# Three of the last eight x tiles side by side instead of two, a fourth accumulation bank, two more raw weight places

### What is the reference?

```python
h = rms_norm(x, attn_norm)
qkv, z, a, b, xb, yb, gate_gdn, gate_lru = split(h @ w_in)      # 3072, 1024, 8, 8, 1024, 1024, 2048, 2048 columns
q, k, v = split(silu(causal_conv(qkv)))                         # q, k L2-normalised per head
o_gdn = rms_norm(gated_delta(q, k, v, a, b), gdn_norm) * silu(z)
xc = causal_conv(xb) + bias
r, i = sigmoid(xc @ w_gate_a + ..), sigmoid(xc @ w_gate_x + ..) # block-diagonal, 8 blocks of 128
o_lru = scan(exp(-c*r*..), sqrt(..) * i * xc) * gelu(yb)
merged = sigmoid(gate_gdn) * (o_gdn @ w_branch_gdn) + sigmoid(gate_lru) * (o_lru @ w_branch_lru)
x = x + merged @ w_out
x = x + relu(rms_norm(x, mlp_norm) @ w_up)**2 @ w_down
out = rms_norm(x, final_norm)
```

### Which lines change?

The last three x tiles (x5, x6, x7) go side by side through the channel blocks instead of the last two, with g0 spread among them and half of g7 beside x4; half an own tile of g less lies ahead of the end of the wide tiles, and the same half more behind it. A fourth bank for tiles is taken from the two banks of the small products, which now share one. w_raw has 14 places instead of 12. The room comes from a token mask of one column per 64 tokens, one own_sum buffer instead of two before the o tiles, and g_bc lying over prod_b; that adds waits around both. The front of a unit forms the diagonal and the decayed product per head, in 4 + 4 instructions in place of 4 over all heads. In the delta rule's plan `invert` of step 2 now stands before `apply` of step 1. The first l tile waits for each head of the LRU by itself, and the LRU's weight loads are issued two steps later.

```diff
-RAW, SPLIT, LOOK = 12, 2, 1
+RAW, SPLIT, LOOK = 14, 2, 1
-TILE_BANKS = (0, 1, 6)
+TILE_BANKS = (0, 1, 6, 3)
-NORM_BANKS = (7, 3)
+NORM_BANKS = (7,)
     ("x0 x1", "g4 g5"),
     ("x2 x3", "g6 g7-"),
-    ("x4 x5", "-g7 g0"),
-    ("x6 x7", "g1-"),
-    ("", "-g1 g2 g3 l0 l1 l2 l3"),
+    ("x4", "-g7"),
+    ("x5 x6 x7", "g0"),
+    ("", "g1 g2 g3 l0 l1 l2 l3"),
-STEPS = [("invert", 0, 0.5), ("apply", 0, 1.5), ("invert", 1, 1.0), ("apply", 1, 2.0), ("invert", 2, 1.0),
-         ("apply", 2, 2.0), ("invert", 3, 4.0), ...
+STEPS = [("invert", 0, 0.5), ("apply", 0, 1.5), ("invert", 1, 1.0), ("invert", 2, 1.0), ("apply", 1, 1.0),
+         ("apply", 2, 2.0), ("invert", 3, 4.5), ...
-LAST = (("x", 6), ("x", 7))
+LAST = (("x", 5), ("x", 6), ("x", 7))
+FIRST_PAIRED = next(i for i, m in enumerate(FOLD_TILES) if TILES[m][0] == "o")
-        own_sum = sb("own_sum", [P, 2, COLS])
+        own_sum = sb("own_sum", [P, COLS])
-        token_mask = sb("token_mask", [P, T])
+        token_mask = sb("token_mask", [P, T // TO])
-            ks, vs, g_bc, unused_bc = [...]
+            ks, vs = [...]
-        unused = sb("unused", [P, KT, TO])
-                    xs, k_s, e_g = decay, vnew, lt
+                    xs, k_s, e_g, g_bc = decay, vnew, lt, prod_b
+                own_sum_b = sb("own_sum_b", [P, COLS], where=past_both)
         # decay_inputs (SP)
+                    sp.wait_ge(ab_tok, 1)            # u == 0
+                    if u >= 2:
+                        sp.wait_ge(vnew_done, u - 1)
-                    elif job == "lru" and stage == 6 and TILES[index][1] + 2 < HEADS:
+                    elif job == "lru" and stage == 8 and TILES[index][1] + 2 < HEADS:
         # norm_wait (PE)
-                if use >= 2:
-                    pe.wait_ge(norm_free[use % 2], use // 2)
+                if use >= len(NORM_BANKS):
+                    pe.wait_ge(norm_free[use % len(NORM_BANKS)], use // len(NORM_BANKS))
         # begin (PE)
-                    if kind == "l":
-                        pe.wait_ge(lru_ready, HEADS)
+                if kind == "l" and index == 0:
+                    pe.wait_ge(lru_ready, k0 + 1)
         # apply, stage 1 (ACT)
+                    if u + 1 < UNITS:
+                        act.wait_ge(coef_done, u + 2)
                     run(prod_b[:, :, :], bank4(B_R), ACT.Copy).then_inc(lxr_copied, 1)
         # fold_step, stage 0 (ACT)
-                    if i >= 2:
+                    if i == FIRST_PAIRED:
+                        act.wait_ge(o_ready, 2)
+                        act.wait_ge(vnew_done, UNITS)
+                    elif 0 < i < FIRST_PAIRED:
+                        act.wait_ge(fold_done, i)
+                    elif i > FIRST_PAIRED:
                         act.wait_ge(fold_done, i - 1)
         # invert, stage 2 (DVE)
-                    chain.then(tt(xts[:, :, :], bank4(B_XT), all_heads(ident[:, :]), ALU.mult))
-                    tt(lt[:, :, :], bank4(B_XT), decay[:, :, :], ALU.mult).then_inc(kk_read, 1)
-                    chain.then(nc.vector.tensor_reduce(sc[:, 8, :], xts[:, :, :], mybir.AxisListType.X, ALU.add))
+                    for h in range(GH):
+                        diagonal = stt(out=xts[:, h, :], in0=bank4(B_XT)[:, h, :], scalar=1.0, in1=ident[:, :],
+                                       op0=ALU.mult, op1=ALU.mult, accum_out=sc[:, 8, h:h + 1])
+                    chain.then(diagonal)
...
-                    dve.wait_ge(kk_read, u + 1)
-                    tt(lt[:, :, :], lt[:, :, :], per_head(sc[:, 6, :]), ALU.mult).then_inc(lt_ready, 1)
+                    for h in range(GH):
+                        decayed_h = stt(out=lt[:, h, :], in0=bank4(B_XT)[:, h, :], scalar=sc[:, 6, h:h + 1], in1=decay[:, h, :],
+                                        op0=ALU.mult, op1=ALU.mult)
+                    decayed_h.then_inc(lt_ready, 1)
```

More of the change, by code:

```diff
@@ L101 @@
     ("x2 x3", "g6 g7-"),
-    ("x4 x5", "-g7 g0"),
-    ("x6 x7", "g1-"),
-    ("", "-g1 g2 g3 l0 l1 l2 l3"),
+    ("x4", "-g7"),
+    ("x5 x6 x7", "g0"),
+    ("", "g1 g2 g3 l0 l1 l2 l3"),
 ]
 UNITS_END = 9.0
-STEPS = [("invert", 0, 0.5), ("apply", 0, 1.5), ("invert", 1, 1.0), ("apply", 1, 2.0), ("invert", 2, 1.0),
-         ("apply", 2, 2.0), ("invert", 3, 4.0), ("invert", 4, 1.8), ("apply", 3, 1.2), ("invert", 5, 1.8),
+STEPS = [("invert", 0, 0.5), ("apply", 0, 1.5), ("invert", 1, 1.0), ("invert", 2, 1.0), ("apply", 1, 1.0),
+         ("apply", 2, 2.0), ("invert", 3, 4.5), ("invert", 4, 1.8), ("apply", 3, 1.2), ("invert", 5, 1.8),
          ("invert", 6, 1.8), ("apply", 4, 1.0), ("invert", 7, 1.8), ("invert", 8, 1.8), ("invert", 9, 2.8),
@@ L414, in build_program @@
         with ExitStack() as unit_inputs:
-            ks, vs, g_bc, unused_bc = [sb(n, [P, GH, P], where=unit_inputs) for n in ("ks", "vs", "g_bc", "unused_bc")]
+            ks, vs = [sb(n, [P, GH, P], where=unit_inputs) for n in ("ks", "vs")]
         x1 = sb("x1", [P, KT, TO])
-        unused = sb("unused", [P, KT, TO])
         with ExitStack() as before_merge:
@@ L487, in build_program @@
         kv_stored = [sem(f"kv_stored{k}") for k in range(S_RING)]
-        norm_free = [sem(f"norm_free{n}") for n in range(2)]
+        norm_free = [sem(f"norm_free{n}") for n in range(len(NORM_BANKS))]
         yq_ready, tq_ready, sqq_ready = sem("yq_ready"), sem("tq_ready"), sem("sqq_ready")
@@ L493, in build_program @@
         kk_done, vt_done, kt_done, ks_done = sem("kk_done"), sem("vt_done"), sem("kt_done"), sem("ks_done")
-        kk_read = sem("kk_read")
         lt_ready, last_cleared, last_ready, xs_ready = sem("lt_ready"), sem("last_cleared"), sem("last_ready"), sem("xs_ready")
@@ L551, in norm_bank @@
         def norm_bank(*key):
-            return NORM_BANKS[NORM_USE[key] % 2]
+            return NORM_BANKS[NORM_USE[key] % len(NORM_BANKS)]
         def norm_done(engine, *key):
-            engine.sem_inc(norm_free[NORM_USE[key] % 2], 1)
+            engine.sem_inc(norm_free[NORM_USE[key] % len(NORM_BANKS)], 1)
         def done_wait(engine, n):
@@ L593, in updates_before, with fold_input @@
             return u - u // CHUNKS
+        def fold_input(i):
+            return own_sum_b if i >= FIRST_PAIRED and (i - FIRST_PAIRED) % 2 == 0 else own_sum
         def kv_row(m):
@@ L1028, in _ @@
                             mm = narrow(ps[:, bank, f * width + n0:(f + 1) * width],
-                                        own_sum[:, i % 2, f * P:(f + 1) * P], fold[:, :])
+                                        fold_input(i)[:, f * P:(f + 1) * P], fold[:, :])
                         mm.then_inc(fold_done, 1)
@@ L1128, in conv_bias @@
             def conv_bias(i):
-                run(xc[:, :], token_mask[:, :], ACT.Copy, scale=par[:, R_LCB + i:R_LCB + i + 1]).then_inc(bm_ready, 1)
+                run(xc[:, :].rearrange("p (b t) -> p b t", t=TO), token_mask[:, :].unsqueeze(2).to_broadcast([P, T // TO, TO]),
+                    ACT.Copy, scale=par[:, R_LCB + i:R_LCB + i + 1]).then_inc(bm_ready, 1)
             def lru(m, s):
@@ L1211, in fold_step @@
                         act.wait_ge(r_col_ready, r + 1)
-                        run(own_sum[:, i % 2, :], ps[:, bank, :], ACT.Copy, scale=r_col[:, r:r + 1]).then_inc(sum_ready, 1)
+                        run(fold_input(i)[:, :], ps[:, bank, :], ACT.Copy, scale=r_col[:, r:r + 1]).then_inc(sum_ready, 1)
                     else:
                         scale = {"l": 0.25, "o": 0.5}.get(kind, 1.0)
-                        run(own_sum[:, i % 2, :], ps[:, bank, :], ACT.Copy, scale=scale).then_inc(sum_ready, 1)
+                        run(fold_input(i)[:, :], ps[:, bank, :], ACT.Copy, scale=scale).then_inc(sum_ready, 1)
                 if s == 1 and kind == "q":
@@ L1739 @@
     aps["x_t"] = given("x_t", (P, KT, T))
-    aps["token_mask"] = given("token_mask", (P, T))
+    aps["token_mask"] = given("token_mask", (P, T // TO))
     out = nc.dram_tensor("out_t", (P, KT, TO), F32, kind="ExternalOutput").ap()
@@ L1749 @@
         seen[T - end:] = x[:end]
-        token_mask = np.zeros((P, T), x.dtype)
-        token_mask[:, T - end:] = 1.0
+        token_mask = np.zeros((P, T // TO), x.dtype)
+        token_mask[:, (T - end) // TO:] = 1.0
         in_maps.append({f"{name}_in": array for name, array in {
```

### What did one profiled run look like?

The page is one execution under the profiler, slowest core; times in us unless marked ns, Lnnn a source line. Parts: engine busy times, 40 slices in busy tenths (PEclk is TensorE's granted clock), DMA queues, the critical chain, the costliest instruction groups (busy, mean ns, idle before and its releaser), DMA issues.

```text
span 1036.1 us, 13671 instructions; the slowest of 8 cores (1027.5 to 1036.1 us)
## 1 busy us (share of the span) xinstructions
PE 866.2 (84%) x5674; PEld 461.3 (45%) x5674; DVE 397.1 (38%) x708; ACT 228.6 (22%) x349; POOL 25.8 (2%) x56
## 2 busy tenths in 40 slices
PE   6998999999999989899988999676766666666666
PEld 4666866765666656566744434111211111111122
DVE  5788576665766666667564201000000000000001
ACT  5632212212212453343333202111111100000000
POOL 3000000000000000000000000000000000000000
PEclk9999999999999999999999999999999999999999
DMA  8873377666676776566999999999999999999995
GB/s 250 243 218 103 94 196 210 175 214 184 179 209 180 220 219 163 166 179 180 284 334 334 331 295 335 340 333 327 344 341 329 343 340 334 336 343 339 334 332 212
DMA packets 65390, 269.98 MB, mean 261 GB/s; under 512 B 8488, under 2 KB 22824, under 8 KB 43568
## 3 DMA queue, kind: packets, MB, share of 16 engines
q1 hardware_dynamic: 64016, 264.90, 81.6%
q0 software_dynamic: 1312, 4.21, 1.0%
HBM read 264.35 MB, written 4.73 MB: 260 GB/s over the span
## 4 chain that ended last, share of the span: by engine, by line
DMA 43%; PE 40%; DVE 13%; issue 2%; ACT 2%; SPq 0%; DVEq 0%; ACTq 0%
DMA w_more<-w_stream_in 20%; PE ps L828 18%; DMA w_raw<-w_stream_in 16%; PE ps L852 9%; PE ps L869 5%; DMA w_late<-w_stream_in 4%; PE ps L874 4%; DMA w_early<-w_stream_in 3%; DVE w_lo L1300 2%; DVE y_t L1309 2%; PE ps L1012 1%; PE ps L860 1%; DVE act L1653 1%; DVE rstd L1666 1%; PE ps L1016 1%
## 5 line engine op out<-in xcount | busy, mean ns | idle before, releaser
L828 PE MATMUL ps<-act,w_hi 128*128 128x512 f32 x768 | 259.4, 419 | 15.8 <-DVE act L1653 8.4
L828 PEld LDWEIGHTS ps<-act,w_hi 128*128 128x128 f32 x768 | 140.4, 192 | 61.7 <-issue 20.7
L1633 DVE TENSOR_TENSOR x<-x,ps 128x256 f32<-128x256 f32 x8 | 3.4, 421 | 414.7 <-PE ps L869 414.7
L828 PE MATMUL ps<-act,w_lo 128*128 128x512 f32 x384 | 154.2, 401 | 0.0
L852 PE MATMUL ps<-w_more,u_f 128*64 128x512 f32 x256 | 62.9, 606 | 35.0 <-DMA w_more<-w_stream_in 34.9
L852 PE MATMUL ps<-w_raw,own_f 128*64 128x512 f32 x360 | 88.5, 602 | 0.0
L828 PEld LDWEIGHTS ps<-act,w_lo 128*128 128x128 f32 x384 | 73.6, 192 | 18.2
L852 PE MATMUL ps<-w_more,gate 128*64 128x512 f32 x224 | 56.8, 620 | 25.4 <-DMA w_more<-w_stream_in 25.2
L852 PE MATMUL ps<-w_raw,gate 128*64 128x512 f32 x192 | 47.7, 605 | 22.3 <-DMA w_raw<-w_stream_in 22.3
L1300 DVE TENSOR_TENSOR w_lo<-w_raw,w_hi 128x1024 fp32r<-128x1024 f32 x41 | 50.1, 1222 | 33.9 <-ACT w_hi L1065 33.7
L1215 ACT ACTIVATE own_sum<-ps 128x512 f32<-128x512 f32 x16 | 9.5, 597 | 227.1 <-PE ps L852 227.1
(11 more groups left out here) (277 smaller groups left out, 970.2 us busy)
## 6 DMA issues: line engine op xcount, KB each, us to landing
w_more<-w_stream_in SPq DMA_DIRECT2D x80, 1024.0 KB, 9.3
w_raw<-w_stream_in SPq DMA_DIRECT2D x125, 512.0 KB, 7.1
w_raw<-w_stream_in SPq DMA_DIRECT2D x57, 1024.0 KB, 9.3
w_late<-w_stream_in SPq DMA_DIRECT2D x20, 1024.0 KB, 9.4
w_early<-w_stream_in SPq DMA_DIRECT2D x20, 512.0 KB, 5.9
w_early<-w_stream_in SPq DMA_DIRECT2D x10, 1024.0 KB, 9.5
kv_scratch<-s_t POOLq DMA_DIRECT2D x16, 256.0 KB, 6.4
x_raw<-x_t_in SPq DMA_DIRECT2D x3, 1024.0 KB, 16.2
```

What stands on the lines that cost most here:

```text
L828: mm = nc.tensor.matmul(ps[:, bank, :], wt[:, SPLIT_INDEX[n] % SPLIT, w], a[:, k, :], start=first and kk == 0 and i == 0, stop=last and kk ...
```

### What were the times without the change?

| | |
|---|---|
| time, median of 3 runs | 1039.15 us (1036.77 to 1041.19) |
| profiled execution | 1037.81 us, span 1036.1 us (cores 1027.5 to 1036.1) |
| TensorE (PE) busy | 866.2 us, 84% |
| VectorE (DVE) busy | 397.1 us, 38% |
| ScalarE (ACT) busy | 228.6 us, 22% |
| HBM read | 264.35 MB |
| chain that ended last | DMA 43%, PE 40%, DVE 13% |
| own products, L852 with own_f | 360 matmuls, 88.5 us busy together, 602 ns each |
| one wide product, L828 | 419 ns each, two overlapping; 1152 of them, 413.6 us busy |

### Did it help?

The edit saved 1.2% of the run time.

The changed kernel takes 1026.11 us (median of 4, 1025.16 to 1027.16) against 1040.17 us (median of 4) for the kernel before: ratio 0.9879, 95% interval 0.9857 to 0.9902, so 1.0 to 1.4% faster. The forecast was 1037 us with a range of 1029 to 1044 us. The profiled execution has a span of 1023.4 us on its slowest core, core 2 again.

The account below looks back on a forecast made before the run. TensorE was taken to bound the kernel up to the last wide tile, near 525 us, then the DMA engines at 335 GB/s. Terms: 3.1 + 1.2 - 2 = about 2 us gained, so 1037 us, range 1029 to 1044.

Parts of the forecast that it names:

- the delta-rule units: Small products ahead of the last wide tile: per-head instructions about even and off the path; new step order given no term.
- two more places: In the weight stream's w_raw: two more places for pieces were worth 2 x 1.57 = 3.1 us.
- the price of being ahead: Behind the last wide tile, stream saturated: each 512 KB piece ahead or behind moves the end by 1.57 us.
- a full ring: All weight places occupied behind the wide tiles: claimed to cap the stream's lead, set by place count and TensorE's progress.
- the dip of the DMA share at 580 to 600 us: Share 0.94 with TensorE at 20.00 of 20 us, read as full places; up to 1.2 us of it goes.
- the new LRU waits: Three LRU heads behind the wide tiles and a single small-product bank: some 2 us of new TensorE waits.
- The per-head form: Per-head instructions in the unit front: claimed about even and off the path, with no size given.

### Why the prediction missed

**The main cause.** The kernel became 1.2% faster mainly because TensorE, which sets the pace of the weight stream up to the last wide tile, waited less there, and it reached the l tiles 14.2 us earlier. Most of that is one swap in the plan of the delta-rule units (the recurrence, cut in eight units of small products): the product of a unit's k with itself, and with it VectorE's work on it, stands ahead of a step of the previous unit instead of behind it. VectorE can then start its 5.6 us of first work on the unit, its front, nearly at once, and TensorE hardly waits any more for `prod_e`, a small masked copy by VectorE between two of the unit's products: 14.2 us of such waits before, 2.6 after; up to the last wide tile 9.0 and 1.4. With only the new order put into the kernel before, the time fell by 0.74% (1022.78 against 1030.11 us, interval 0.58 to 0.90%); with only that product moved it fell by 0.72%; with only the old order put back into the changed kernel, 1.0% of the 1.2% was gone and the waits were 10.1 us, 8.3 of them up to the last wide tile. The rest of the gain is mostly the two more places, 0.4%.

**Right: the price of being ahead.** The prediction said that the end moves with the stream once it is saturated, at 1.57 us for a piece of 512 KB. The stream had brought the same 122 MB at the first d product, 14.3 us earlier, and the cores' mean span fell by 13.8 us. With the old order put back into the changed kernel TensorE reached the l tiles 13.3 us later than in the changed kernel, but the stream was 1.8 MB further on at the first d product: what counts is how far the stream is, not when TensorE arrives.

**Right in size: two more places.** The prediction gave them 3.1 us. With 12 places instead of 14 the changed kernel took 0.40%, 4.1 us, more (1 to 7 us by the intervals), and the stream was 0.9 MB behind at the same point of the work. But they gained it while the wide tiles ran, not by a full ring behind them, as the prediction had it.

**Wrong: what the dip of the DMA share at 580 to 600 us was.** The prediction read 0.94 as full places, and capped the lead by them. With 14 places the share there is 0.92. The dip goes with the load of the core's own x (x1, 512 KB), issued at 588.5 us before and at 581.7 us after; the weight issue behind it held the queue for 6.6 us, though its place had been free for 7 us. So no 1.2 us came back, and, what matters more, there was no cap: what TensorE gained before the stream ran at full rate went to the end. No run leaves the x1 load out, so that it makes the dip is read from the traces alone.

**Right in size, wrong in effect: the new LRU waits.** The prediction expected 2 us of new TensorE waits from three LRU chains in a row and from the single bank of the small products, and took them off the gain. Of the kernel after, TensorE, in order of time:

```profile
521.11 1.13 PE L1023 MATMUL ps<-y_t,w_gx 128*128 128x512 f32 x2 [0.82 <-ACTq L555]
...
536.29 1.12 PE L1019 MATMUL ps<-y_t,w_ga 128*128 128x512 f32 x2 [1.26 <-DVE y_t L1325]
...
538.24 1.12 PE L1023 MATMUL ps<-y_t,w_gx 128*128 128x512 f32 x2 [0.82 <-ACTq L555]
```

That is 2.9 us. The last LRU step ends at 545.6 us, ahead of the first l product at 551.7, so the l tiles don't wait for it. These waits lie behind the last wide product (505.2 us on this core), where the stream already ran at its full rate, and what they cost is out of sight in the total: with the last two tiles side by side instead of three the ratio was 0.9887 against 0.9879.

**Wrong, and the step that decided it: the delta-rule units.** The prediction called VectorE's front of a unit "about even and off the path", took TensorE for full up to about 525 us, and gave the new order of the steps no term at all. Off the path it was not. TensorE sets the pace up to the last wide tile, so its waits there move the end, and those for prod_e were its largest item in the kernel before: 14.2 us, 9.0 of them up to the last wide tile. One lies in a stretch that the prediction itself read, 470 to 480 us, where TensorE is busy for 8.31 of 10 us:

```profile
476.93 0.69 PE L869 MATMUL ps<-prod_e,xts 128*64 128x64 f32 x16 [1.69 <-DVE prod_e L1533]
```

The missing term is 7.3 us by the run with the new order alone, 9.2 us by the mean of its cores' spans. The per-head form was rightly called small: the front took 5.6 us before and 5.0 after, and the new order without it lowers the waits just as far. The Trainium skill (VectorE: DVE Perf Modes, section on the TRN2 errata) gives (N + 151)/0.96 ns for a float32 tensor_tensor of N elements and 691 ns at 512; worked out from it, 291 ns at 128 is an estimate. The trace agrees, with 0.69 us for one instruction over four heads and 0.28 to 0.29 us for one (a scalar_tensor_tensor) over a single head. In the trace the four short ones of the decayed product span 1.12 us, more than one long one of 0.69 us, and they pay only by replacing two.

**What the clock added.** As a wait of 2.69 us ended, TensorE's clock fell to 1.2 GHz for 3.4 us, which by estimate lost another 1.7 us. Up to the l tiles such stretches cost 7.0 us per core before and 3.8 us after, 3.2 of the 14.2 us. Some follow other waits than those for prod_e (three at 55 to 107 us on core 2 in both kernels). The Trainium skill (TensorE: Matmul & The Clock Gate, section "What's actually happening") has the same two levels, 1.2 and 2.4 GHz, for the idle and the busy engine; the granted share of 0.51 in that stretch and 1.00 around it agree.

**What stays open.** The new order alone gives 0.74% and the two places 0.40%, together 1.14% of 1.21%; the rest is within the intervals. The changed kernel with the old order kept only 0.2% by its slowest core, but 0.30% by the mean of its cores' spans, where the places are worth 0.4%, so the parts add up to within about 0.1%. The per-head front, the fourth bank and the rearranged buffers were not tried alone; the sums leave them next to nothing together. Nor was it tried whether the early product works because the front itself ends sooner, or because the weight split and the LRU steps behind it do; in the unit shown both are true.

### What carries over to other kernels?

Where one engine is full and all engines walk the same plan in order, look first at what that engine waits for in the small work strewn between its large products, and at whether the engine that it waits for had itself been idle shortly before, waiting for something that could have been issued earlier. Here VectorE's 25 us of idle time ahead of the front of the units, not its speed, made TensorE wait, and moving one product ahead of another one brought more than the new tiling and the places together. Count only the waits up to where another resource takes over: with only the later steps of the units moved earlier, 4.8 us of waits went, 3.3 of them behind the last wide tile, and the time fell by 0.1 to 0.2%, under 2 us. A change with many parts has to be priced by the parts that touch the full engine's waits, whatever its title names.

### What did the runs show that was not expected?

A DMA share a little under 1.00 need not mean that the queue had no free place: around the one load of x1, 512 KB in rows of 64 tokens, the stream fell from 335 to 288 GB/s over a stretch of 20 us (344 to 298 after the change), and the issue behind it took 6.6 us (5.4 after) instead of 0.33.

The same kernel before took 1030 and 1032 us on two other chips and 1039 us on the first, a difference between chips of about two thirds of that between the two kernels.
